# Input slabs 2 to 7 of a fused transformer layer turned on VectorE from 32 by 32 squares instead of on TensorE

**Trace summary.** The page is one execution under the profiler, slowest core; times in us unless marked ns, Lnnn a source line. Parts: engine busy times, 40 slices in busy tenths (PEclk is TensorE's granted clock), DMA queues, the critical chain, the costliest instruction groups (busy, mean ns, idle before and its releaser), DMA issues.

```text
span 719.8 us, 12421 instructions; the slowest of 8 cores (714.2 to 719.8 us)
## 1 busy us (share of the span) xinstructions
PE 694.8 (97%) x5095; PEld 664.2 (92%) x5095; DVE 460.2 (64%) x938; ACT 275.6 (38%) x444; POOL 32.8 (5%) x55
## 2 busy tenths in 40 slices
PE   7999999999999999999999999999999999999993
PEld 4899999999999999998888988889799999999993
DVE  5798666767675864347568776776655555554435
ACT  3655151525252524234344334543643333333320
POOL 1000000000000000020210000000000000000003
PEclk9999999999999999999999999999999999999998
DMA  7862222212123102426898668835247545445401
GB/s 209 244 196 85 80 69 64 83 49 73 49 73 94 55 13 78 114 63 174 173 174 156 125 113 193 231 126 196 83 158 254 184 176 176 176 176 179 173 1 61
DMA packets 67576, 92.64 MB, mean 129 GB/s; under 512 B 34400, under 2 KB 57208, under 8 KB 61632
## 3 DMA queue, kind: packets, MB, share of 16 engines
q1 hardware_dynamic: 65248, 84.69, 41.4%
q10 hardware_dynamic: 2272, 7.16, 3.0%
HBM read 76.72 MB, written 13.15 MB: 125 GB/s over the span
## 4 chain that ended last, share of the span: by engine, by line
PE 87%; DVE 7%; DMA 2%; ACT 2%; issue 1%; POOL 0%; SPq 0%; POOLq 0%; ACTq 0%; DVEq 0%
PE psum L865 22%; PE psum L866 22%; PE psum L867 22%; PE psum L1030 6%; PE psum L1011 2%; PE psum L825 2%; PE psum L1012 1%; PE psum L946 1%; DVE cv L1649 1%; PE psum L912 1%; PE psum L929 1%; DVE cv L1648 1%; DMA xb<-in_x_win 1%; DMA w_raw<-in_w_ch 1%; PE psum L1152 1%
## 5 line engine op out<-in xcount | busy, mean ns | idle before, releaser
L1998 DVE TENSOR_TENSOR s_lo<-s_raw,s_hi 128x2048 fp32r<-128x2048 f32 x37 | 84.8, 2292 | 73.1 <-ACT s_hi L1506 72.9
L1506 ACT ACTIVATE s_hi<-s_raw 128x2048 fp32r<-128x2048 f32 x35 | 67.0, 1915 | 112.3 <-PE psum L867 112.3
L865 PE MATMUL psum<-h_hi,s_hi 128*128 128x264 f32 x352 | 100.9, 287 | 0.0
L866 PE MATMUL psum<-h_lo,s_hi 128*128 128x264 f32 x352 | 100.7, 286 | 0.0
L867 PE MATMUL psum<-h_hi,s_lo 128*128 128x264 f32 x352 | 100.3, 285 | 0.0
L865 PE MATMUL psum<-hT_hi,wx_hi 128*128 128x256 f32 (+1 forms) x320 | 94.1, 294 | 1.7 <-DVE hT_lo L1798 1.1
L867 PE MATMUL psum<-hT_hi,wx_lo 128*128 128x256 f32 (+1 forms) x320 | 91.9, 287 | 0.0
L866 PE MATMUL psum<-hT_lo,wx_hi 128*128 128x256 f32 (+1 forms) x320 | 91.9, 287 | 0.0
L865 PE MATMUL psum<-hT_hi,wk_hi 128*128 128x256 f32 (+2 forms) x248 | 74.3, 300 | 0.9 <-DVE wk_lo L1614 0.9
L867 PE MATMUL psum<-hT_hi,wk_lo 128*128 128x256 f32 (+2 forms) x248 | 72.5, 292 | 0.0
L866 PE MATMUL psum<-hT_lo,wk_hi 128*128 128x256 f32 (+2 forms) x248 | 72.5, 292 | 0.0
(11 more groups left out here) (294 smaller groups left out, 1539.4 us busy)
## 6 DMA issues: line engine op xcount, KB each, us to landing
s_raw<-in_w_stream SPq DMA_DIRECT2D x37, 1024.0 KB, 5.7
xb<-in_x_win ACTq DMA_DIRECT2D x13, 512.0 KB, 3.4
w_raw<-in_w_ch SPq DMA_DIRECT2D x10, 512.0 KB, 4.1
kB<-k_hi_ch SPq DMA_DIRECT2D x6, 592.0 KB
kA<-k_hi_ch SPq DMA_DIRECT2D x6, 592.0 KB, 6.6
kA<-k_lo_ch SPq DMA_DIRECT2D x6, 592.0 KB, 9.3
v_heads<-v_stage SPq DMA_DIRECT2D x16, 192.0 KB, 2.3
k_hi_ch<-kst_hi SPq DMA_DIRECT2D x8, 384.0 KB, 2.6
```

The costliest lines, as they stand in the source:

```text
L865: pe.matmul(out, lhs[0], rhs[0], start=first, stop=False)
L866: pe.matmul(out, lhs[0], rhs[1], start=False, stop=False)
L1506: a.activation(s_hi[u % HR][:, :, :], s_raw[u % RR][:, :, :], ACT.Copy).then_inc(s_hi_done, 1)
L1998: v.tensor_tensor(s_lo[u % HR][:, :, :], s_raw[u % RR][:, :, :], raw_view(s_hi[u % HR][:, :, :]), ALU.subtract).then_inc(s_lo_done, 1)
```

**Timings so far.**

| what | before |
|---|---|
| median of 2 runs | 721.02 us (720.14 to 721.9) |
| the profiled execution's own time | 721.65 us |
| its span (slowest core, core 3) | 719.8 us |
| spans of the 8 cores | 714.2 to 719.8 us |
| mean granted TensorE clock | 0.989 to 0.994 |
| PE busy | 694.8 us (97%) |
| DVE busy | 460.2 us (64%) |
| ACT busy | 275.6 us (38%) |
| chain that ended last | PE 87%, DVE 7%, DMA 2%, ACT 2% |
| 65 to 107 us: PE, DVE busy; DMA share | 41.96, 29.23 us; 0.24 |
| 107 to 149 us | 41.96, 28.16 us; 0.22 |
| 149 to 189 us | 40.00, 24.65 us; 0.21 |
| 189 to 229 us | 40.00, 26.72 us; 0.30 |
| 229 to 269 us | 39.78, 31.76 us; 0.11 |
| 269 to 314 us | 45.00, 17.93 us; 0.30 |
| what PE waited for on others, 60 to 320 us | DVE hT_lo 0.2 us |

**Computes.**

```python
def layer_norm(x, g, b):
    mu = jnp.mean(x, axis=-1, keepdims=True)
    var = jnp.mean(jnp.square(x - mu), axis=-1, keepdims=True)
    return (x - mu) * lax.rsqrt(var + LN_EPS) * g + b
...
h = layer_norm(x, ln_in_g, ln_in_b)          # (2048 + 64 rows, 1024)
proj = jnp.einsum('bld,de->ble', h, w_in)    # needs h with its 1024 features on the partitions
```

**Modification.** For slabs 2 to 7, each slab's rows are loaded a second time as squares of 32 rows by 32 features (four DMAs, single buffer x_squares), beside the rows that now serve only for the moments; means and scales are written to memory and read back in the order of the squares. VectorE norms the squares in place (8 pieces), turns them with its 32 by 32 transpose into hT_raw (2 pieces), and applies gain and bias per feature (8 pieces); ScalarE copies the high part (2 pieces) and VectorE takes the low part (2 pieces). TensorE's transposes, ScalarE's h_high and VectorE's h_low are left for the 64 further rows alone. The rows of the last two tiles are still normed as rows at the end of slab 6, for later use. The first two weight units that share memory with the squares load later, at the end of slab 6.

```diff
+        def squares_load(s):                                   # SyncE's queue
+            x = t["x_win"][s * SLAB:(s + 1) * SLAB].rearrange("(i r) (k q j) -> q i r k j", i=SQ, q=P // SQ, j=SQ)
+            for q in range(P // SQ):
+                sp.dma_start(xq[q * SQ:(q + 1) * SQ, :, :, :], x[q]).then_inc(squares_in, 16)
+
+        def stats_round(s):
+            n = s - BLOCK_SLABS
+            sp.wait_ge(rstd_done, TPS * s + TPS)
+            sp.dma_start(row_stats[s].rearrange("t p c -> p t c"), rm[:, TPS * n:TPS * n + TPS, :]).then_inc(stat_out, 16)
+            sp.wait_ge(stat_out, 16 * (n + 1))
+            if n:
+                sp.wait_ge(turned, 2 * n)
+            for q in range(P // SQ):
+                sp.dma_start(mr[q * SQ:(q + 1) * SQ, :, :],
+                             row_stats[s].rearrange("t p c -> (t p) c").rearrange("(i r) c -> i r c", i=SQ)).then_inc(squares_in, 16)
...
         for s in range(SLABS):
+            if 0 < s < OWN - 1:
+                stats_round(s + 2)
+                squares_load(s + 2)
...
         # TensorE
-                if 0 < s < OWN and pos == 3:
-                    transposes(TPS * (s + 1))
-                if 0 < s < OWN and pos == 6:
-                    transposes(TPS * (s + 1) + 1)
...
         # ScalarE
+        def cols_high(s, blocks):
+            act.wait_ge(scaled, KT * (s - BLOCK_SLABS) + blocks[-1] + 1)
+            a.activation(hT_hi[:, blocks[0]:blocks[-1] + 1, cols_of(s)], hT_raw[:, blocks[0]:blocks[-1] + 1, cols_of(s)],
+                         ACT.Copy).then_inc(block_hi, len(blocks))
...
         # VectorE
+        def squares_normed(s, part):
+            if part == 0:
+                dve.wait_ge(squares_in, 16 * 2 * (P // SQ) * n)
+            for r in SQ_HALVES[part]:
+                ch.done(v.tensor_scalar(xq[:, r, :, :], xq[:, r, :, :], mr[:, r, 0:1], mr[:, r, 1:2], ALU.subtract, ALU.mult))
+
+        def squares_turned(s):
+            dve.wait_ge(full, GROUP[(s - 2,) + slab_groups(s - 2)[-1]] + 1)
+            ch.step(v.tensor_scalar(norm_cols[:, s, :, :], norm_cols[:, SLABS, :, :], real[:, s:s + 1], None, ALU.mult))
+            for part in SQ_HALVES:
+                r0, r1 = part[0], part[-1] + 1
+                v.transpose(hT_raw[:, :, cols_of(s)].rearrange("p k (i r) -> p r k i", i=SQ)[:, r0:r1, :, :], xq[:, r0:r1, :, :]).then_inc(turned, 1)
+
+        def cols_scaled(s):
+            for b in range(KT):
+                h = hT_raw[:, b, cols_of(s)]
+                v.tensor_scalar(h, h, norm_cols[:, s, 0, b:b + 1], norm_cols[:, s, 1, b:b + 1], ALU.mult, ALU.add).then_inc(scaled, 1)
+
+        def cols_low(s, blocks):
+            v.tensor_tensor(hT_lo[:, b0:b1, c], hT_raw[:, b0:b1, c], raw_view(hT_hi[:, b0:b1, c]),
+                            ALU.subtract).then_inc(block_lo, len(blocks))
...
         for s in range(SLABS):
+            if 0 < s < OWN - 1:
+                norm_moments(TPS * (s + 2))
+                norm_moments(TPS * (s + 2) + 1)
             if 0 < s < OWN:
-                norm_a(TPS * (s + 1))
+                squares_normed(s + 1, 0)
             for pos, (kind, i) in enumerate(slab_groups(s)):
...
                 if s and pos == 2:
                     prefix_weights(s - 1)
                     prefix_x(s - 1, 0)
+                if 0 < s < OWN and pos == 2:
+                    squares_normed(s + 1, 1)
+                    squares_turned(s + 1)
...
+                if 0 < s < OWN and pos == 5:
+                    cols_scaled(s + 1)
+                if 0 < s < OWN and pos in (6, 7):
+                    cols_low(s + 1, COL_HALVES[pos - 6])
```

More of the change, by code:

```diff
@@ L148 @@
 BLOCK_TILES, BLOCKS = BLOCK_SLABS * TPS, BLOCK_SLABS * KT
+NORMED = SLABS * KT
+SQ = 32
+COL_HALVES = (range(0, KT // 2), range(KT // 2, KT))
+SQ_HALVES = (range(0, 4), range(4, 8))
+H_COUNT = {SAMPLE_T: BLOCK_TILES + 1, TILES - 3: BLOCK_TILES + 2, TILES - 2: BLOCK_TILES + 3}
 BLOCK_BANK = ((3, 4, 5, 6, 7, 1, 2, 3), (3, 4, 5, 6, 7, 3, 4, 5))
@@ L238, in build @@
     v_heads = nc.dram_tensor("v_heads", [FH, P, SEQ // P, HD], F32).ap()
+    row_stats = nc.dram_tensor("row_stats", [SLABS, TPS, P, 2], F32).ap()
     v_sample = nc.dram_tensor("v_sample", [DEC, FH, HD], F32).ap()
@@ L280, in build @@
     xrs = put("xrs", "xrs", 0, [P, CB, CHIST + DEC])
-    ck = [put(f"cache_k{i}", "raw", i * FOX_W * 4, [P, FOX_W]) for i in range(2)]
+    ck = [put(f"cache_k{i}", "xr", 5 * 336 * 4 + i * FOX_W * 4, [P, FOX_W]) for i in range(2)]
+    hT_raw = put("hT_raw", "hT", KT * 576 * 4, [P, KT, 576])
+    xq = put("x_squares", "raw", 0, [P, SLAB // SQ, KT, SQ])
     cv = put("cv", "cv", 0, [P, CB, MIX])
@@ L299, in build @@
     h0 = (put("h0", "cv", 0, [P, KT, SLAB]), put("h1", "xwbt", 0, [P, 5, SLAB]))
-    norm_cols = put("norm_cols", "cv", KT * SLAB * 4, [P, BLOCK_SLABS, 2, KT])
+    norm_cols = put("norm_cols", "cv", KT * SLAB * 4, [P, SLABS + 1, 2, KT])
+    at = KT * SLAB * 4 + (SLABS + 1) * 2 * KT * 4
+    mr = put("means_and_scales", "cv", at, [P, SLAB // SQ, 2])
+    rm = put("row_moments", "cv", at + SLAB // SQ * 8, [P, SAMPLE_T - BLOCK_TILES, 2])
     norm_rows = put("norm_rows", "kst", 0, [2 * KT, P])
@@ L477, in slab_cols, with cols_of @@
         return slice(SLAB - (HALO if wide else 0), SLAB + MIX)
+    def cols_of(s):
+        return slice((s % 2) * SLAB, (s % 2) * SLAB + SLAB)
     def weight(u):
@@ L515, in build, with moments_at @@
     HI = {g: n for n, g in enumerate(g for g in GROUPS if g[1] in ("k", "q", "ck"))}
+    def moments_at(tile):
+        return rm[:, tile - BLOCK_TILES, :] if BLOCK_TILES <= tile < SAMPLE_T else mv[:, tile % 3, :]
     def rows_bank(tile):
@@ L627, in _ @@
             sp.dma_start(dst[:], src).then_inc(norm_in, 16)
+        squares_load(BLOCK_SLABS)
         sp.wait_ge(zeros_done, 1)
@@ L632, in _ @@
         for s in range(SLABS):
+            if 0 < s < OWN - 1:
+                stats_round(s + 2)
+                squares_load(s + 2)
             for kind, i in slab_groups(s):
                 g = GROUP[s, kind, i]
+                if (s, kind, i) == (0, "v", 1):
+                    stats_round(BLOCK_SLABS)
                 if kind == "v":
@@ L652, in _ @@
                             sp.dma_start(k_view(scr, w), src[:, :, 0:SLAB]).then_inc(k_out, 16)
-                if (s, kind, i) == (5, "v", 10):
+                if (s, kind, i) == (OWN - 1, "v", 13):
+                    sp.wait_ge(turned, 2 * (SLABS - BLOCK_SLABS))
                     for u in range(2):
@@ L688, in _ @@
         sp.wait_ge(gates_done, SLABS)
-        sp.dma_start(t["out_logf"], lf[:, 14:16, :]).then_inc(logf_out, 16)
-        sp.dma_start(t["out_slogf"], lf[0:DEC, KB - 1, :]).then_inc(logf_out, 16)
+        sp.dma_start(t["out_logf"], lf[:, 14:16, :]).then_inc(y_out, 16)
+        sp.dma_start(t["out_slogf"], lf[0:DEC, KB - 1, :]).then_inc(y_out, 16)
         sp.wait_ge(full, len(GROUPS))
@@ L757, in norm @@
             pool.wait_ge(moments, tile + 1)
-            g.tensor_tensor(rstd[0:r, k:k + 1], mv[0:r, k, 1:2], half[0:r, 0:1], ALU.pow).then_inc(rstd_done, 1)
+            own = moments_at(tile)
+            to = own[0:r, 1:2] if BLOCK_TILES <= tile < SAMPLE_T else rstd[0:r, k:k + 1]
+            g.tensor_tensor(to, own[0:r, 1:2], half[0:r, 0:1], ALU.pow).then_inc(rstd_done, 1)
         for tile in range(TILES):
@@ L809, in _ @@
         x = xb[0:OWN8, 2, :]
-        pool.wait_ge(ln4_in, 32)
+        pool.wait_ge(lf_in, 48)
         pool.wait_ge(n4, 1)
@@ L821, in transposes @@
             r = rows(tile)
-            pe.wait_ge(h_done, tile + 1)
-            pe.wait_ge(*((h_lo, tile - BLOCK_TILES) if tile > BLOCK_TILES else (block_lo, BLOCKS)))
+            pe.wait_ge(h_done, H_COUNT[tile])
+            pe.wait_ge(block_lo, BLOCKS)
             for b in range(KT):
@@ L941, in chunk @@
                 pe.wait_ge(q_in[i], 16 * 4 * (h // 2 + 1))
-                pe.wait_ge(*((max_row, h) if h else (h_lo, TILES - BLOCK_TILES)))
+                pe.wait_ge(*((max_row, h) if h else (h_lo, 1)))
             if h * NCH + n >= 2:
@@ L953, in _ @@
             if s >= BLOCK_SLABS:
-                pe.wait_ge(h_lo, slab_tiles(s)[-1] + 1 - BLOCK_TILES)
+                pe.wait_ge(block_lo, KT * (s + 1))
+            if s == OWN:
+                pe.wait_ge(h_lo, 1)
             for pos, (kind, i) in enumerate(slab_groups(s)):
@@ L1088, in pool_products @@
         def pool_products():
-            pe.wait_ge(late_in, 32)
+            pe.wait_ge(late_in, 48)
             pe.wait_ge(pool_done, 1)
@@ L1206, in _ @@
             if f < 2:
-                pe.wait_ge(block_lo, BLOCKS + max(H2_AT[pair], H2_AT[pair + 1]) + 1)
+                pe.wait_ge(block_lo, NORMED + max(H2_AT[pair], H2_AT[pair + 1]) + 1)
             else:
@@ L1214, in _ @@
                 if f == 0 and half_ == 0:
-                    pe.wait_ge(block_lo, BLOCKS + n + 1)
+                    pe.wait_ge(block_lo, NORMED + n + 1)
```

(84 more changed lines are left out.)

24 lines of the change are left out of this document (11 added, 13 removed).

**Estimate beforehand.** In slabs 1 to 6 only TensorE was taken to bound the kernel, so work off its queue comes off the end: 721.0 - 10.6 + 1 = 711.4 us, with 8 in 10 from 707 to 722 us.

**Effect.** The edit cost 0.91% of the run time.

The changed kernel takes 728.65 us (median of 11 runs) where the kernel before takes 722.07 us (median of 10): a ratio of 1.0091 with a 95% interval of 1.006 to 1.0123, so slower by 6.6 us. The forecast was 711.4 us. The profiled execution took 729.39 us; its spans go from 714.3 to 727.6 us.

What follows compares the result with a forecast made beforehand.

Steps and rivals of the forecast that it cites:

- What TensorE loses in work: Slabs, TensorE's queue: transposes of twelve tiles removed, eight matmuls each, 0.88 us a set, 10.6 us off the end.
- VectorE's addition: VectorE per slab: loses 7.8 us, gains 6.5 and 5.2 us, net 4 us more on 25 to 32 busy; it fits.
- The squares in 128-byte packets: Squares' loads: 8,192 packets a slab, 18 to 40 us, refilled in some 27 us; hidden at 18, not at 40.
- both prices: Cost per packet from the queue's share: 35 ns in the slabs, 79 ns under load.
- The failed step: TensorE, all slabs: parts fall between convolution and key tiles, so 1 us of new waits was allowed in all.
- The rival that was named: Upper packet price, VectorE stands at each slab's start, six slabs grow 4 to 8 us: about 740 us; over 2% slower 0.12.

**Why the forecast was wrong.**

The main cause: before slab 2 can be normed, its means and scales must be stored in memory and read back, two DMAs one after the other, issued where the queues are full. On the slowest core they took 19 us (stored from 58.8, landed 68.2, read back by 78.2 us), VectorE stood 12.6 us in front of the squares, and TensorE behind it 10.6 us, once, with 2.7 us more at half clock. With the read-back alone left out for slab 2 (stand-in means and scales loaded at the start of the kernel instead), the cores whose mean granted clock stayed above 0.97, the undisturbed cores, ended at 709.7 us at the median (705.6 to 713.4), against 723.2 with it (713.6 to 733.5, in the changed kernel's own runs) and 717.3 in the kernel before on the same chip. That kernel's own time, 728.3 us, doesn't show it: in each of its six runs two or four other cores had a granted clock of 0.95 and ended at 723 to 730 us.

- What TensorE loses in work, forecast at 0.88 us for each of twelve sets of transposes, 10.6 us: right. A slab takes 1.71 us less (36.82 to 35.11 us), 10.3 us in six.
- VectorE's addition, put at 4 us a slab and hidden: right in size, partly by luck, and right in the conclusion. From one state's product to the next VectorE was busy 28.3 us and not 24.3, 4.1 us more. Two misses cancel in it: the block transposes took 2.12 us each and not 1.3, while the sixteen pieces of 256 columns, which overlap, kept VectorE busy for 5.4 us and not 6.5. The steady slabs show no wait of TensorE for it. It left little slack for a late transfer, though: with the squares of slab 2 moved behind the state's work, VectorE still stood in front of them, up to 8.1 us, and TensorE then waited 6.2 and 2.9 us for the keys' low parts (longest undisturbed core 724.3 us, 719.6 in the kernel before on the same chip).
- The squares in 128-byte packets, forecast to take 18 to 40 us a slab with 27 us of room: harmless in the steady slabs, and cheaper than both prices (35 and 79 ns a packet). The queue's packets went from 65,248 to 117,568 and its time from 41.4% of 719.8 us to 47.8% of 727.6, on 16 engines: 797 us of engine time for 52,320 packets, 15 ns each. The other queue's 2,272 packets, as many as before, took 5.4% of the span and not 3.0%, some 280 us of engine time more. No steady slab waited for the squares.
- The failed step: "so I allow 1 us of new TensorE waits in all". The sum counted the squares' megabyte but not the 2 KB of moments that go through memory and back, for which it had no term at all. Their round trip cost 13.3 us (10.6 and 2.7) on the slowest core. The first turned rows of slab 1 came another 2.3 us later, as the moments of slab 2 now stand ahead of the gates on VectorE. With them 721.0 - 10.3 + 15.6 is 726.3 us, against 728.65 measured and 722.07 for the kernel before in the same runs. The rest is of the size of a stand of 3.0 us, at half clock behind it, that the slowest core had in the attention stage; its cause stays open.
- The rival that was named, VectorE standing at each slab's start as packets are dear, 740 us, is not what happened: the stand came once and not six times, and what VectorE waited for were the means and scales, not the squares. The squares' packets had a part in it even so, as they hold up the store: loading slab 2 in 4 KB pieces brought the median of the undisturbed cores to 719.5 us, but left the longest at 726.0 us.

What slowed the two DMAs is in part shown. In the changed kernel the store took 10.8 us and the read 8.7 us (medians of eight cores). With slab 2 loaded in large pieces the store took 7.4 us; with 1.5 MB of rows, which ScalarE's queue loads around it, moved to later, the store took 10.1 and the read 3.5 us; with both 6.3 and 5.7 us, and the longest undisturbed core fell to 718.7 us, where the kernel before has 720.2 on that chip. Against the kernel before, the longest undisturbed core stood at +6 us with the change, at -1.5 us with both mended, and at -8.3 us without the read-back: about half of the way is the two kinds of crowding, and how the other half divides is open. The crowding by rows is the change's own doing: on the slowest core it issued four tiles of 512 KB, at 56.6 and 67.0 us, the second pair just ahead of the read, where the kernel before issued one, at 65.5 us. The Trainium skill, "DMA: Bandwidth & Descriptors", section "Queues, rings and completion order", says that the increment that reports a DMA lands only after every earlier write of that DMA engine, whichever queue it came from. The runs agree with it for the read, 8.7 us behind the loads of the other queue and 3.5 without them, but don't prove it against plain sharing of the engines.

**What to carry to other kernels.**

A detour of even 2 KB through memory costs two landings in sequence, and beside full queues these took 10.8 and 8.7 us here: count it as a term of its own, and look at the first round apart from the steady ones. Ask of each new wait on an in-order engine what else stands behind it; moving the wait is no cure where the engine is nearly full. Read a gain off equal points of successive rounds, where it can be seen even if the total time went up.

**What the runs showed of the hardware.**

- The 32 by 32 transpose on VectorE of 128x1024 f32, written with a stride, took 2.12 us, where a subtraction over as many elements took 1.23 us.
- A stand of 10.6 us put TensorE's granted clock at 0.50, and cost 2.7 us behind it. With the stand filled by products the clock stayed at 1.00 on six cores; on two, where 2.6 and 3.6 us of it were left, it was 0.78 and 0.62 in the window from 80 to 85 us.
- A store of 2 KB took 8.0 to 13.7 us beside loads of 128-byte packets on its own queue and of rows on another, and 4.6 to 8.2 us with the packets large and most of the rows moved away.
- In the kernel without slab 2's read-back two cores of a die ran at a granted clock of 0.81 from 520 to about 665 us, with the other six at 1.00: 150 products in 20 us instead of 168, 16 us in all. The Trainium skill, "TensorE: Matmul & The Clock Gate", Part 1, tells of a limiter that takes a whole die to 13/16 once three of its cores run dense products. The level agrees (0.81), the reach doesn't: here the two other cores of the die stayed at 1.00.
